# A two-block transformer kernel: weight splits, evictions and copies issued in another order on ScalarE and VectorE, last sums of squares moved to VectorE

**Trace summary.** One profiled execution on the slowest core, in us unless ns is written; L12 is line 12 of the kernel. 1 busy time (PEld: TensorE's weight loads), 2 busy tenths in 40 slices (PEclk: granted clock), 3 DMA queues, 4 the chain that ended last, 5 costly groups with the idle time before them and its releaser, 6 DMA issues.

```text
span 1036.7 us, 20130 instructions
## 1 busy us (share of the span) xinstructions
PE 1024.2 (99%) x8769; PEld 1005.0 (97%) x8769; DVE 694.4 (67%) x675; ACT 518.6 (50%) x585; POOL 97.2 (9%) x97
## 2 busy tenths in 40 slices
PE   9999999999999999999999999999999999999997
PEld 8999999999999999999999899999999999999997
DVE  6665565767767766565678976697757677656562
ACT  6444444635736554443456476554545554444344
POOL 2000000300200200000022740110000120000001
PEclk9999999999999999999999999999999999999999
DMA  9666656475453647656546553434534535665541
GB/s 309 212 206 195 203 183 202 162 234 163 124 202 123 212 154 235 206 168 202 191 143 184 164 163 111 134 123 125 161 122 163 179 107 176 231 203 176 194 156 41
DMA packets 148240, 179.92 MB, mean 174 GB/s; under 512 B 3981, under 2 KB 135298, under 8 KB 148178
## 3 DMA queue, kind: packets, MB, share of 16 engines
q1 hardware_dynamic: 147504, 177.55, 53.1%
q0 software_dynamic: 400, 1.33, 0.5%
q10 hardware_dynamic: 274, 0.13, 0.0%
HBM read 177.95 MB, written 1.05 MB: 173 GB/s over the span
## 4 chain that ended last, share of the span: by engine, by line
PE 83%; DVE 8%; ACT 5%; issue 3%; DMA 0%; DVEq 0%; ACTq 0%
PE ps L1510 26%; PE ps L1511 25%; PE ps L1512 25%; ACT w_hi L1173 3%; DVE w_lo L1340 3%; PE ps L1918 1%; ACT ar L372 1%; DVE x_lo L1346 0%; DVE ss L1417 0%; DVE ar L1374 0%; DVE ar L1370 0%; DMA ar<-in_vectors_dram 0%; ACT L1149 0%; PE ps L1864 0%; PE ps L1868 0%
## 5 line engine op out<-in xcount | busy, mean ns | idle before, releaser
L1340 DVE TENSOR_TENSOR w_lo<-stage,w_hi 128x2048 fp32r<-128x2048 f32 x164 | 379.9, 2320 | 184.3 <-ACT w_hi L1173 184.1
L1510 PE MATMUL ps<-x_hi,w_lo 128*128 128x256 f32 (+1 forms) x1480 | 416.8, 282 | 2.6 <-DVE w_lo L1340 2.1
L1512 PE MATMUL ps<-x_hi,w_hi 128*128 128x256 f32 (+1 forms) x1480 | 412.9, 279 | 0.0
L1511 PE MATMUL ps<-x_lo,w_hi 128*128 128x256 f32 (+1 forms) x1480 | 412.8, 279 | 0.0
L1173 ACT ACTIVATE w_hi<-stage 128x2048 fp32r<-128x2048 f32 x164 | 311.8, 1906 | 145.8 <-PE ps L1512 145.4
L1510 PE MATMUL ps<-a_hi,w_lo 128*128 128x256 f32 (+1 forms) x1112 | 310.0, 279 | 1.5 <-DVE w_lo L1340 0.9
L1511 PE MATMUL ps<-a_lo,w_hi 128*128 128x256 f32 (+1 forms) x1112 | 308.1, 277 | 0.0
L1512 PE MATMUL ps<-a_hi,w_hi 128*128 128x256 f32 (+1 forms) x1112 | 308.1, 277 | 0.0
L1510 PEld LDWEIGHTS ps<-x_hi,w_lo 128*128 128x128 f32 x1480 | 278.6, 188 | 9.2 <-issue 6.1
L1512 PEld LDWEIGHTS ps<-x_hi,w_hi 128*128 128x128 f32 x1480 | 278.9, 188 | 0.0
L1511 PEld LDWEIGHTS ps<-x_lo,w_hi 128*128 128x128 f32 x1480 | 278.2, 188 | 0.1
(11 more groups left out here) (309 smaller groups left out, 811.4 us busy)
## 6 DMA issues: line engine op xcount, KB each, us to landing
stage<-in_w_in_dram SPq DMA_DIRECT2D x36, 1024.0 KB, 5.3
stage<-in_ffn_w_down_dram SPq DMA_DIRECT2D x22, 1024.0 KB, 5.0
stage<-in_w_ffn_in_dram SPq DMA_DIRECT2D x22, 1024.0 KB, 5.1
stage<-in_ffn_w_gate_dram SPq DMA_DIRECT2D x21, 1024.0 KB, 5.3
stage<-in_ffn_w_up_dram SPq DMA_DIRECT2D x21, 1024.0 KB, 5.3
stage<-in_w_ffn_out_dram SPq DMA_DIRECT2D x11, 1024.0 KB, 5.0
stage<-in_w_gate_dram SPq DMA_DIRECT2D x8, 1024.0 KB, 5.6
stage<-in_w_out_dram SPq DMA_DIRECT2D x8, 1024.0 KB, 5.1
```

Source lines behind the costliest of these rows:

```text
L1340: nc.vector.tensor_tensor(o, i, b.bitcast(F32), ALU.subtract).then_inc(s["lo_ready"], 1)
L1510: nc.tensor.matmul(o, wl, xh, start=start, stop=False, skip_group_check=skip)
L1511: nc.tensor.matmul(o, wh, xl, start=False, stop=False, skip_group_check=skip)
L1512: return nc.tensor.matmul(o, wh, xh, start=False, stop=stop, skip_group_check=skip)
```

**Starting point.**

| | before |
|---|---|
| median of three runs | 1037.28 us |
| the profiled execution: its own time | 1038.43 us |
| the profiled execution: its span | 1036.7 us |
| TensorE busy | 1024.2 us (99%) |
| VectorE busy | 694.4 us (67%) |
| ScalarE busy | 518.6 us (50%) |
| GpSimd busy | 97.2 us (9%) |
| granted TensorE clock over the span | 0.999 |
| TensorE busy in 0 to 10 us | 8.28 of 10.00 us |
| TensorE busy in 1028.00 to 1036.70 us | 3.32 of 8.70 us |

**Computes.**

```python
def first_block(x, ...):
    h = x
    h = h + 0.5 * swiglu(rmsnorm(h, ffn1_norm), ffn1_w_gate, ffn1_w_up, ffn1_w_down)     # feed-forward 0
    n = rmsnorm(h, mix_norm); z = n @ w_in                                              # mixer 1
    attn = moba_attention(q, k, v); gm = chunked_spatial_gating(...)
    gates = sigmoid(n @ w_gate + b_gate)
    h = h + (gates[..., :D] * (attn @ w_branch_attn) + gates[..., D:] * (gm @ w_branch_gmlp)) @ w_out
    h = h + 0.5 * swiglu(rmsnorm(h, ffn2_norm), ffn2_w_gate, ffn2_w_up, ffn2_w_down)     # feed-forward 1
    return rmsnorm(h, final_norm)

def second_block(x, meta_tokens, ...):
    h = concatenate([meta, x]); u = rms_norm(h, mix_pre_g); proj = u @ w_in              # mixer 2
    y_a = hgrn2_mixer(...) @ w_hg_o; y_b = mla_mixer(...) @ w_mla_o
    h = h + rms_norm((gate_a * y_a + gate_b * y_b) @ w_out, mix_post_g)
    gt, up = split(rms_norm(h, ffn_pre_g) @ w_ffn_in)                                    # feed-forward 2
    return (h + rms_norm((silu(gt) * up) @ w_ffn_out, ffn_post_g))[:, N_META:, :]

# swiglu(x, ...) = (silu(x @ w_gate) * (x @ w_up)) @ w_down;  D = 1024, D_FF = FFN_HIDDEN = 2816
```

**Patch.** No product of weights changes. What changes is the order of instructions on ScalarE, VectorE, GpSimd and TensorE, and which engine adds up the last sums of squares:

- In the first two pairs of each feed-forward, the splits of the slabs that come next stand ahead of, or between, the steps of the hidden chunks. The first pair's hidden chunk, in place of the second's, goes to the spare place.
- At the start, the split of slab 2 stands ahead of a table load on ScalarE and ahead of three of four token copies on VectorE.
- In the first mixer, both halves of the merge stand ahead of the two `lo` parts.
- In the second mixer, slab 3's split stands ahead of the roots on ScalarE and ahead of an inverse on VectorE, the means come after slab 1, slabs 9 and 10 are split one step later, an inverse moves from step 7 to 28, and GpSimd's scaling of `h` moves behind the levels.
- At the end, VectorE adds all eight squares, where GpSimd added six and TensorE the rest.

```diff
         def hidden_part(f, part, J):
-            if J == PAIRS * f + 1:
+            if J == PAIRS * f:
                 return strided(...)
...
# first mixer, VectorE, i == 21
                             nc.vector.tensor_tensor(tC[:, v], tC[:, v], tD[:, v], ALU.add).then_inc(s["merged1b"], 1)
+                        for half in range(2):
                             dve.wait_ge(s["merged1b"], half + 1)
                             merged_lo(1 + half, 4 + 2 * half, 6 + 2 * half)
...
# second mixer, VectorE
+            split_lo(n + 3)
             inverse(6, R2, std[:, 1, :])
-            split_lo(n + 3)
...
-                if i == 6:
+                if i in (6, 7, 8):
                     split_lo(n + i + 2)
-                if i == 7:
+                if i == 28:
                     inverse(7)
...
-                if i not in (5, 37, 42):
+                if i not in (5, 6, 7, 37, 42):
                     split_lo(n + i + 3)
...
# GpSimd: the scaling of h (16 instructions) moves behind the levels
+            pool.wait_ge(s["rstd_ready"], 7)
+            pool.wait_ge(s["xlo_done"], 32)
+            pool.wait_ge(s["o_lo"], 2)
...
             pool.wait_ge(s["mean_done"], 6)
-            sum_squares(ssx, sq, "ysq_done", 0, DC - 2)
...
# ScalarE, ffn
-                gate(J0, n)
-                hidden(J0, n + 1)
-                for b in range(2):
-                    gate(J0 + 1 + b, n + 2 + 3 * b)
-                    hidden(J0 + 1 + b, n + 3 + 3 * b)
-                    split_hi(n + 4 + 3 * b + 3)
+                split_hi(n + 3)
+                silu(J0)
+                split_hi(n + 4)
+                hidden_hi(J0, n + 1)
+                split_hi(n + 5)
+                silu(J0 + 1)
+                split_hi(n + 6)
+                hidden_hi(J0 + 1, n + 3)
+                split_hi(n + 7)
+                gate(J0 + 2, n + 5)
+                hidden(J0 + 2, n + 6)
+                split_hi(n + 10)
...
+            split_hi(2)
             load_table(ACT.Sqrt)
-            split_hi(2)
             root(1, ps[:, 7, 0:SEQ], loaded=True)
...
             load_table(ACT.Sqrt)
+            split_hi(N_MIX2 + 3)
             act.wait_ge(s["mean_done"], 4)
...
             root(4, ps[:, 4, 0:SEQ], loaded=True)
-            split_hi(N_MIX2 + 3)
...
# VectorE, ffn
-                gate(J0, n, first=True)
-                hidden(J0, n + 1, first=True)
-                for b in range(2):
-                    gate(J0 + 1 + b, n + 2 + 3 * b)
-                    hidden(J0 + 1 + b, n + 3 + 3 * b)
-                    split_lo(n + 4 + 3 * b + 3)
+                gate_out(J0, n, first=True)
+                split_lo(n + 3)
+                up_out(J0, n + 1, first=True)
+                hidden_both(J0)
+                hidden_lo(J0)
+                split_lo(n + 4)
+                gate_out(J0 + 1, n + 2)
+                up_out(J0 + 1, n + 3)
+                split_lo(n + 5)
+                hidden_both(J0 + 1)
+                split_lo(n + 6)
+                hidden_lo(J0 + 1)
+                split_lo(n + 7)
+                gate(J0 + 2, n + 5)
+                hidden(J0 + 2, n + 6)
+                split_lo(n + 10)
...
# VectorE, start
-            for b in range(4):
+            tokens_in(3)
+            split_lo(2)
+            for b in range(3):
                 tokens_in(b)
-            split_lo(2)
...
# VectorE, end
             ffn(2, 9, lookahead=False)
+            ssx = ss[:, 0, X0:]
+            for b in range(4):
+                dve.wait_ge(s["ysq_done"], b + 1)
+                for c in (2 * b, 2 * b + 1):
+                    if c == 0:
+                        continue
+                    op = nc.vector.tensor_tensor(ssx, sq[:, 0, :] if c == 1 else ssx, sq[:, c, :], ALU.add)
+                    if c < DC - 1:
+                        seq(op)
+            op.then_inc(s["ss_ready"], 1)
...
# TensorE
                 part(0, (DC - 2, DC - 1)).then_inc(s["slab_used"], 1)
-                mean()
+                if not late:
+                    mean()
                 part(1, (DC - 2, DC - 1)).then_inc(s["slab_used"], 1)
+                if late:
+                    mean()
...
-                pe.wait_ge(s["h_new"], 4)
+                pe.wait_ge(s["h_new"], 1)
                 nc.tensor.matmul(o, ones[:], ss[:, 0, X0:], start=True, stop=False)
...
                     if f == 0 and b == 0:
+                        pe.wait_ge(s["h_new"], 4)
                         pe.wait_ge(s["std_ready"], rec)
...
-                first_slabs(n, [...], [xs, xf], 24, means)
+                first_slabs(n, [...], [xs, xf], 24, means, late=True)
...
                 if k == 3:
-                    token_sums(7, "ysq_done")
+                    pe.wait_ge(s["ss_ready"], 7)
+                    for i in range(NT):
+                        last = nc.tensor.matmul(ps[:, 4, SEQ + 2 * i:SEQ + 2 * i + 2], ss[:, 0, X0 + P * i:X0 + P * i + P], ones[:, 0:2],
+                                                start=True, stop=True)
+                    last.then_inc(s["mean_done"], 1)
```

More of the change, by code:

```diff
@@ L1113, in _ @@
                 pool.wait_ge(s["rope_done"], part + 1)
[L1115 to L1122, removed]
             pool.wait_ge(s["mla_lo"], 4)
@@ L1134, in _ @@
                 nc.gpsimd.tensor_tensor(f[:, :, :, 0, 0], f[:, :, :, 0, 0], f[:, :, :, 1, 0], ALU.mult).then_inc(s["f_total"], 1)
+            pool.wait_ge(s["rstd_ready"], 7)
+            pool.wait_ge(s["xlo_done"], 32)
+            pool.wait_ge(s["o_lo"], 2)
+            fg = vec[:, VEC["final_norm"]:]
+            for c in range(DC):
+                nc.gpsimd.tensor_scalar(h[:, c, :], h[:, c, :], fg[:, c:c + 1], None, ALU.mult).then_inc(s["x2_done"], 1)
+            pool.wait_ge(s["x2_done"], DC)
+            for c in range(DC):
+                nc.gpsimd.tensor_tensor(h[:, c, :], h[:, c, :], rstd[:, 0, X0:], ALU.mult).then_inc(s["x2_done"], 1)
             sum_squares(ssx, sq, "msq_done", 0, DC - 2)
@@ L1195, in ffn, with silu, hidden_hi @@
                 n, J0 = N_FFN[f], PAIRS * f
-                def gate(J, m, it=None):
-                    if J == J0:
-                        split_hi(m + 3, it)
+                def silu(J, it=None):
                     act.wait_ge(s["gate_scaled"], up(J + 1, it, 2))
                     nc.scalar.activation(ga_a, ga_s, ACT.Silu).then_inc(s["silu_done"], 1)
-                    if J > J0:
-                        split_hi(m + 3, it)
-                def hidden(J, m, it=None, pf=True):
+                def hidden_hi(J, m, it=None):
                     act.wait_ge(s["hidden"], up(J + 1, it, 2))
@@ L1210, in hidden, with gate @@
                     nc.scalar.activation(hidden_part(f, 0, J), pair(hid), ACT.Copy).then_inc(s["hid_hi_done"], 1)
+                def gate(J, m, it=None):
+                    silu(J, it)
+                    split_hi(m + 3, it)
+                def hidden(J, m, it=None, pf=True):
+                    hidden_hi(J, m, it)
                     if pf:
                         split_hi(m + 3, it)
-                gate(J0, n)
-                hidden(J0, n + 1)
-                for b in range(2):
-                    gate(J0 + 1 + b, n + 2 + 3 * b)
-                    hidden(J0 + 1 + b, n + 3 + 3 * b)
-                    split_hi(n + 4 + 3 * b + 3)
+                split_hi(n + 3)
[10 more added lines that the diff above has]
+                split_hi(n + 10)
                 loops = (PAIRS - 3) // 2 if lookahead else (PAIRS - 5) // 2
@@ L1360, in ffn, with gate_out @@
                 first_up = pair(ps[:, 0, :]) if f == 0 else ps[:, 6:8, 0:SEQ]
-                def gate(J, m, it=None, first=False):
+                def gate_out(J, m, it=None, first=False):
                     dve.wait_ge(s["slab_used"], up(m + 1, it))
@@ L1365, in gate, with up_out @@
                                             ALU.mult).then_inc(s["gate_scaled"], 1)
-                    split_lo(m + 3, it)
-                def hidden(J, m, it=None, pf=True, first=False):
+                def up_out(J, m, it=None, first=False):
                     dve.wait_ge(s["slab_used"], up(m + 1, it))
@@ L1371, in hidden, with hidden_both @@
                                             ALU.mult).then_inc(s["up_scaled"], 1)
+                def hidden_both(J, it=None):
                     dve.wait_ge(s["up_scaled"], up(J + 1, it, 2))
@@ L1374, in hidden, with hidden_lo @@
                     nc.vector.tensor_tensor(hid, ga_a, up_s, ALU.mult).then_inc(s["hidden"], 1)
+                def hidden_lo(J, it=None):
                     dve.wait_ge(s["hidden"], up(J + 1, it, 2))
@@ L1378, in hidden, with gate @@
                                             ALU.subtract).then_inc(s["hid_lo_done"], 1)
+                def gate(J, m, it=None):
+                    gate_out(J, m, it)
+                    split_lo(m + 3, it)
+                def hidden(J, m, it=None, pf=True):
+                    up_out(J, m, it)
+                    hidden_both(J, it)
```

(5 more changed lines are left out.)

**After the run.** New time over old: 0.9925, so faster.

The changed kernel took 1029.87 us (median of four runs, 1028.70 to 1030.75) beside 1037.41 us before (also four runs): a ratio of 0.9925, 95% interval 0.9913 to 0.9938. The profiled execution took 1028.70 us, the fastest of the four, with a span of 1026.9 us: 9.8 us less than the span before.

What follows compares the result with a forecast made beforehand. TensorE, busy for 99% of the span, was taken to bound the kernel. Gains of 1.8 us (second mixer), 1.7 us (feed-forwards, first mixer) and 0.4 us (tail) sum to 3.9 us, so 1033.4 us, range 1031.6 to 1035.4 us.

Steps and rivals of the forecast that it cites:

- That TensorE bounds the kernel, so only its waits and the end can be won: Whole kernel: TensorE is busy for 99% of the span, so only what it waits for and the tail can be won.
- 1.8 us in the second mixer's first slabs: Second mixer: the 1.0 us wait for the sum of squares and slab 3's 0.8 us wait both go; 1.8 us.
- 1.7 us in the feed-forwards and the first mixer, from five listed waits of 2.2 us: Feed-forwards and first mixer: splits come about one step earlier, against five `w_lo` waits of 2.2 us; 1.7 us taken.
- The later part of the second mixer, taken as a risk only: Second mixer, later splits of slabs 9 and 10 and GpSimd's moved scaling: no gain term, only a risk of about 1040 us.
- the strongest way to a slower end: Second mixer: later splits and GpSimd's scaling miss slabs by 2.30 us each, removed waits return elsewhere; about 1040 us; slower 0.04.
- 0.4 us at the end: Tail: four small matmuls replace twelve, so the reciprocal, at 1031.15 us before, comes about 0.4 us earlier.
- Its first step: Tail: last squares ready at 1028.77 us, two VectorE additions at 0.50 us put the sum at about 1029.9 us.
- That feed-forward 0 may give part back: Feed-forward 0: part of the gain may be lost, as slab 3's split still follows the norm's inverse; no separate size.

**Why the prediction had the direction right and the size wrong.**

The kernel took 1029.87 us against 1037.41 us before; 1033.4 us was predicted, with a range down to 1031.6 us. The main cause is the one that was forecast: gaps in TensorE's stream closed, because the split or eviction that TensorE waited for came earlier in VectorE's and ScalarE's programs. Matched start by start, the closed gaps make 8.00 us of the 9.8 us between the two profiled spans. Putting the old orders back one at a time brought 3.15 us of gaps back in the feed-forwards' first pairs, 2.27 us in the second mixer's first slabs, 1.60 us in its products of the latent rows and 1.10 us in the first mixer's last slabs. Each time the undone part's gaps came back in its own stretch, and no other part's with them. The parts were put back whole: which of the moves inside a part closed which gap is read from the timelines and was not tested alone.

**That TensorE bounds the kernel, so only its waits and the end can be won: right.** The three loops of the feed-forwards take the same time to 0.01 us in both kernels (136.03, 130.59 and 131.05 us).

**1.8 us in the second mixer's first slabs: right in mechanism, a little low.** Two waits were to go, one for the norm's sum and one for slab 3's split, and both went. It gave 2.2 us; with this part alone put back to the old order 2.27 us of gaps came back.

**1.7 us in the feed-forwards and the first mixer, from five listed waits of 2.2 us: the step that failed.** The splits were to come earlier, and the five waits did go, but the term was sized far too small. These stretches gave 5.65 us in the traces (0.47, 0.55, 1.71, 1.64 and 1.28), 4.1 us of it gaps (two that grew taken off). The view of waits was taken as the size of the loss. It counts from the drawn end of the matmul before, 0.28 us after its start, while undisturbed matmuls start every 0.113 us. With the old order of the feed-forwards put back, a wait listed as 0.44 us was a spacing of 0.71 us: 0.60 us lost. Starts 0.36 us apart, which cost 0.35 us each with the spacing behind them, were not listed at all. Then the sum was cut further, to allow for gains given back. In the Trainium skill, Perfetto Trace Analysis, Optimization Strategy, the advice is to find the gaps between slices on the engine in question and what each one waits for. The traces agree that this finds the longer gaps; for the size, and for the short ones, the spacing of starts had to be taken, since the slices overlap (0.28 us long, 0.113 us apart).

**The later part of the second mixer, taken as a risk only: missed.** The prediction gave it no gain and made it the strongest way to a slower end. It gained 1.42 us, and with its splits, its inverse and GpSimd's scaling put back 1.60 us of gaps came back. Before, VectorE did two splits ahead of an eviction, and an inverse and a third split ahead of the next; TensorE started at 582.56 us and 590.00 us right behind those evictions. The listed waits there were 0.2 us for an eviction and one under "issue", which hid what it was. The later splits missed no slab, and GpSimd's moved scaling cost nothing that the traces show: the rest of that mixer took 251.97 us beside 251.77 us.

**0.4 us at the end: right.** From the last product to the end 8.84 us became 8.44 us, and it was 8.84 us again with the old sums put back (together with the old start). Its first step was added up a little high: squares ready at 1028.77 us and two additions of 0.50 us make 1029.8 us, not 1029.9 us; in the changed kernel the sum ended 0.98 us behind the squares.

**That feed-forward 0 may give part back: right, and more than that.** The splits and copies moved at the start gained nothing: with these put back (together with the old sums at the end) the first pairs of feed-forward 0 took 0.60 us less, 0.39 us of it gaps. TensorE got slab 2 earlier and waited for slab 3, whose split ended 0.3 us later. The 0.32 us by which the first product came earlier is not shown to be a gain either: it came at 9.38 to 10.07 us in the traces that share the new start, and at 9.67 us with the old one.

What is left over is chance that no term foresaw. A second trace of the changed kernel was 1.9 us longer, 1.13 us of it even pitch and 0.72 us one gap ahead of slab 3 in feed-forward 0, in the same program. So of the 9.8 us between the first two spans about two are luck, and the medians' 7.5 us, or 6.75 us when both were timed again (1037.93 to 1031.18 us), are the fairer size. For the same reason the single parts of about one microsecond are shown by their gaps in the traces and not by the times. Against the forecast of 3.9 us, the mis-sized and the missed term, 4.1 us and 1.6 us of gaps where 1.7 us and nothing were put, account for the miss.

**What to carry to other kernels.**

On a pipelined engine that is 99% busy, size a wait by the spacing of starts on both sides of it less the usual spacing, not by the idle time that the view lists; and look for short gaps that the view leaves out, evictions above all. Where one engine both prepares operands and evicts results, ask at each step which of the two the bounding engine needs first, and look where two preparations stand ahead of an eviction: here TensorE waited behind these, and no longer with one ahead of each. A stretch whose first wait is closed can gain nothing if the next operand comes no earlier: here it came 0.3 us later.

**What the runs showed of the hardware that was not expected.**

The same stream of matmuls (128x128 weights, 256 columns) ran at two even pitches, 0.113 and 0.118 us, at a granted clock of 1.00 (the 2.4 GHz level) in both: 100 and 96 matmuls in 11 us of the same slabs in two traces of one program. The slower pitch held for five slabs and more. In the kernel before it began at a gap of 0.26 us (334.34 us); behind much the same gap (0.28 us), with the first mixer's old merge put back, the fast pitch went on, and in four other traces the slow pitch ran through these slabs with no gap there. The feed-forward loops ran at the fast one in every trace. What chooses it stays open. In the Trainium skill, TensorE: Matmul & The Clock Gate, Back-to-back issue gap, the spacing of an isolated warm matmul is N/2.4 + 2.5 ns, an estimate of 109 ns at N = 256, and a stream with weight loads is said to be set by both operations. Neither pitch here is 109 ns, and the measured ones decide.
